# Moving the second gate chunk of a step next to the first, in a hybrid attention decoder step on one core

## The chip, the core and the metric

The program runs on one core of a Trainium2 chip. Its time is device microseconds from the first to the last instruction of one execution, with what lies around it. TensorE is called PE, VectorE DVE, ScalarE ACT, GpSimd POOL and SyncE SP, as the profile does. Each engine takes its own instructions in the order in which they are written and waits on semaphores that the others raise; nothing reorders them at run time, and this kernel has no scheduler: the order is the order of the Python code in the block of each engine.

## The reference

Two decoder layers are computed for 256 prompt positions and 8 sample positions (264 columns). Cut to what matters here:

```python
def token_mixer(x, pos, past_kv, win_buf, gla_s0, p):
    z = x @ p['w_in']
    q, kv6, nsa_g, gq, gk, gv, g_lr, g_r, mg = jnp.split(z, SPLIT_POINTS, axis=-1)
    ...
    o_nsa = g[..., 0:1] * o_cmp + g[..., 1:2] * o_sel + g[..., 2:3] * o_win
    ...
    o_gla, gla_s = gla_chunked(gq, gk, gv, log_a, gla_s0)
    ...
    a = o_nsa.reshape(B, T, NSA_HEADS * HEAD_DIM) @ p['w_nsa_up']
    c = o_gla.reshape(B, T, GLA_HEADS * GLA_DV) @ p['w_gla_up']
    m_a, m_c = jnp.split(mg, 2, axis=-1)
    y = (jax.nn.sigmoid(m_a) * a + jax.nn.sigmoid(m_c) * c) @ p['w_out']
```

The merge gates `mg` are 2048 of the columns of `x @ w_in`: 16 chunks of 128. They need nothing but `x` and their weights, and are wanted only at the end of the mixer, so the kernel uses them to fill the attention stage.

## The kernel before, in words

All activations lie transposed, features on partitions and the 264 positions along the free side. A product in nearly full precision is made of three fast products: ACT rounds the weights to a high part, DVE subtracts to get a low part, and PE adds high x high, high x low and low x high (lines 669, 670 and 671 of the program). One gate chunk is `gate_chunk(e)`, 8 blocks of the contraction by 3 products, 24 matmuls of 128x264; e runs from 0 to 27, and 12 to 27 are the 16 merge-gate chunks. For each e there are four pieces of work on three engines:

- ACT: `split_gate_hi(e)` rounds the weights (line 1198), as soon as they have landed and ACT comes to it.
- DVE: `split_gate_lo(e)` subtracts (line 1546), after the rounding.
- PE: `gate_chunk(e)` waits for the semaphore `gate_lo_d` that the subtraction raises, and for a free one of the two `acc` banks.
- ACT: `gate_sigmoid(i)` with i = e - 12 reads the bank and makes the sigmoid with three activations (lines 1189, 1259, 1260).

The stage in question is a loop over k = 0 to 8 in each of the two layers, written out once for PE, once for ACT and once for DVE. A step k has two units (heads) of window and selected attention. PE writes the scores (line 839), DVE masks them and finds the maximum (`unit_max`, lines 1716 to 1718), ACT takes the exponential (`unit_exp`, lines 1284 and 1286), DVE scales (`unit_prob`, lines 1725 to 1728), and one step later PE transposes (`prob_tr`, line 609), DVE copies (`prob_in`, line 1742) and PE multiplies by the values (`values`, lines 861 and 867). Between these each step has a piece of other work, which this text calls the side work: logarithmic decays, sample attention, the linear-attention scores, states and outputs. It goes from PE to DVE and ACT and partly back.

In this text the chunk 2k + 14 of a step is its even chunk, 2k + 15 its odd chunk. The order in a step k from 1 to 5 was:

- PE: scores, transposes, even chunk, values, side work, odd chunk.
- DVE: `unit_max` twice, `prob_in` twice, `unit_prob` twice, the subtraction for the odd chunk, side work, the subtraction for the even chunk of the next step.
- ACT: `unit_exp` twice, sigmoid of the even chunk, copy of the values (`pair_out`, line 1353), side work, rounding for the next even chunk, sigmoid of the odd chunk, rounding for the next odd chunk.

At steps 2 and 5 DVE also has `gla_factors` between `prob_in` and `unit_prob`. In step 0 the subtractions for chunks 14 and 15 both stand ahead of the loop. The weights come in tiles of 256 columns through a ring of four buffers that SP fills; SP waits for the last product that used a buffer. Banks of `tr` and `sc` (two of each) go in a fixed order of names, and each product waits until its bank has been read.

Of the kernel before, what the change touches and what calls it, by code (L numbers as in the profile page):

```python
# [101 lines left out]
def build(nc, A, O):  # L102
# [18 lines left out]
    def slot_of(l, t):  # L121

        return (l * TILES + t) % RING

    def gate_tile(e):

        return T_GLA + e // 2 if e < 12 else T_MG + (e - 12) // 2

    def gate_name(e):

        return f"gla{e}" if e < 8 else f"gr{e - 8}" if e < 12 else f"mg{e - 12}"
# [14 lines left out]
    with ExitStack() as ctx:  # L146
# [38 lines left out]
        def gate_hi(e):  # L185

            if e < 22:
                a = (0 if e < 12 else 8 * NT) + 4 * NT * (e % 2)
                flat = mg_flat[:, a:a + 1024]
            else:  # L190
                flat = v1_flat[:, 1024 * (e % 2):1024 * (e % 2) + 1024]
            return flat.rearrange("p (k n) -> p k n", k=KD)
# [409 lines left out]
        def _(pe):  # L602
# [27 lines left out]
            for l in range(LAYERS):  # L630
                def wait(sem_, value):

                    pe.wait_ge(sem_, value)
# [29 lines left out]
                def split_chunk(name, w, n, hi, lo, k0=0, kn=KD, first=True, last=True):  # L663

                    bank = acc.bank(name)
                    if first:
                        wait(acc.done, acc.free(l, name))
                    for k in range(kn):
                        mm(bank[:, 0:NT], w[0](k0 + k, n), hi(k0 + k), start=(first and k == 0), stop=False)  # L669
                        mm(bank[:, 0:NT], w[0](k0 + k, n), lo(k0 + k), start=False, stop=False)  # L670
                        ins = mm(bank[:, 0:NT], w[1](k0 + k, n), hi(k0 + k), start=False, stop=(last and k == kn - 1))  # L671
                    if last:
                        ins.then_inc(acc.ready, 1)
                    return ins
# [14 lines left out]
                def gate_chunk(e):  # L689

                    name, n = gate_name(e), e % 2
                    hi, lo = gate_hi(e), wlo[slot_of(l, gate_tile(e))]
                    wait(gate_lo_d.sem, gate_lo_d.at(l, e + 1))
                    split_chunk(name, ((lambda k, _: hi[:, k, :]), (lambda k, _: lo[:, k, 128 * n:128 * n + 128])), n,
                                lambda k: x_hi[:, k, :], lambda k: x_lo[:, k, :])
# [137 lines left out]
                def scores(p):  # L833

                    t, c = p // 4, p % 4
                    bs = [take(sc, f"sc{2 * p + g}") for g in range(2)]
                    for br in range(2):
                        for g in range(2):
                            ins = mm(bs[g][:, 256 * br:256 * br + 128 * (t + 1)], qR[64 * g:64 * g + 64, c, 128 * t:128 * t + 128],
                                     kvT[64 * g:64 * g + 64, 2 + 2 * br, 0:128 * (t + 1)], start=True, stop=True)  # L840
                            if br == 1:
                                ins.then_inc(sc.ready, 1)

                def prob_tr(u):
                    t = u // 8
                    wait(u_prob.sem, u_prob.at(l, u + 1))
                    b = take(tb, f"pt{u}")
                    for br in range(2):
                        for kb in range(t + 1):
                            n = br * (t + 1) + kb  # L850
                            ins = tr(b[:, 128 * n:128 * n + 128], PS[:, u % 2, br, 128 * kb:128 * kb + 128], 0, 128)
                    ins.then_inc(tb.ready, 1)
# [17 lines left out]
                def compressed_tr(t):  # L870
                    wait(c_prob.sem, c_prob.at(l, t + 1))
                    for a in range(2):
                        b = take(tb, f"pc{t}{a}")
                        for i in range(4):
                            ins = tr(b[0:NWIN, 128 * i:128 * i + 128], CS[:, t, 4 * a + i, :], 0, 128)
                        ins.then_inc(tb.ready, 1)
# [144 lines left out]
                for k in range(9):  # L1021
                    if k < 8:
                        scores(k)
                    if k == 5:
                        compressed_tr(1)
                    if k >= 1:
                        prob_tr(2 * k - 2)
                        prob_tr(2 * k - 1)
                    if k < 8:
                        gate_chunk(2 * k + 14 if k < 7 else 27)  # L1030
                    if 1 <= k < 8:
                        values(k - 1)
                    if k == 0:
                        log_decays()
                        compressed_tr(0)
                    elif k == 1:
                        sample_probs()
                        sample_decays()
                        decays(0)
                    elif k == 2:  # L1040
                        gla_scores(0)
                        sample_values()
                    elif k == 3:
                        sample_rows_tr()
                        gla_update(0, 0)
                        gla_update(0, 1)
                    elif k == 4:
                        gla_values(0)
                        decays(1)
                    elif k == 5:  # L1050
                        head_squares(0)
                        gla_scores(1)
                    elif k == 6:
                        gla_update(1, 0)
                    elif k == 7:
                        sample_output()
                        gla_values(1)
                        gla_update(1, 1)
                        sample_output_tr()
                    elif k == 8:  # L1060
                        head_squares(1)
                        values(7)
                    if k in updates_at:
                        sample_update(updates_at[k])
                    if k < 6:
                        gate_chunk(2 * k + 15)
                head_squares(2)


# [64 lines left out]
        def _(act):  # L1134
# [43 lines left out]
            for l in range(LAYERS):  # L1178
# [8 lines left out]
                def evac(name, dst, func=ACT.Copy, m=128, **kw):  # L1187
                    act.wait_ge(acc.ready, acc.filled(l, name))
                    A_(dst, acc.bank(name)[0:m, 0:NT], func, **kw).then_inc(acc.done, 1)  # L1189
# [64 lines left out]
                def gate_sigmoid(i):  # L1254

                    m = mgT[:, i, :]
                    evac(f"mg{i}", m, ACT.Exp, scale=-1.0)
                    act.wait_ge(acc.done, acc.emptied(l, f"mg{i}"))
                    link(A_(m, m, ACT.Ln, bias=1.0))
                    A_(m, m, ACT.Exp, scale=-1.0).then_inc(mg_sig.sem, 1)  # L1260
# [94 lines left out]
                for k in range(9):  # L1355
                    if k < 8:
                        unit_exp(2 * k)
                        unit_exp(2 * k + 1)
                    if k < 8:
                        gate_sigmoid(2 * k + 2 if k < 7 else 15)  # L1360
                    if 1 <= k < 8:
                        pair_out(k - 1)
                    if k == 0:
                        log_decays()
                    elif k == 1:
                        act.wait_ge(tb.done, tb.emptied(l, "elas"))
                        A_(ela[:, :, :], ela[:, :, :], ACT.Exp, scale=1.0 / TAU).then_inc(ela_d.sem, 1)
                        decays(0)
                        decays_after(0)
                    elif k == 2:  # L1370
                        sample_values()
                    elif k == 4:
                        rms_squares(0)
                        decays(1)
                        decays_after(1)
                    elif k == 5:
                        rms_scale(0)
                    elif k == 7:
                        sample_outputs()
                        rms_squares(1)  # L1380
                    elif k == 8:
                        rms_scale(1)
                        rms_squares(2)
                        pair_out(7)
                    if 2 * k + 16 < GATES:
                        split_gate_hi(2 * k + 16)
                    if k < 6:
                        gate_sigmoid(2 * k + 3)
                    if 2 * k + 17 < GATES:
                        split_gate_hi(2 * k + 17)  # L1390
                rms_scale(2)
# [666 lines left out]
```

## Time and profile before

| | |
|---|---|
| median of 3 runs | 1065.38 us (1062.21 to 1066.46) |
| profiled execution, its own time | 1063.36 us |
| span of the profiled execution | 1061.6 us, mean granted TensorE clock 0.946 |
| PE busy | 946.1 us (89%) |
| DVE busy | 674.9 us (64%) |
| ACT busy | 498.4 us (47%) |
| POOL busy | 130.5 us (12%) |

The profiled execution lies 1.76 us above its span and 2.02 us below the median. Granted clock 1.0 is 2.4 GHz and 0.5 is 1.2 GHz. PE busy counts pipelined matmuls, so it is no measure of how full PE is.

### The profile page before, as it was taken

What the parts mean: (1) busy time and instruction counts of PE and PEld (TensorE: products, weight loads), DVE (VectorE), ACT (ScalarE), POOL (GpSimd) and SP (SyncE); (2) the same over time, 40 slices, a digit from 0 to 9 for tenths busy, and PEclk for the clock granted to TensorE, in tenths of its full rate; (3) what the DMA queues carried; (4) which work ended last, traced back from release to release, by engine and by line L of the source; (5) the groups of instructions that cost most, each with busy time, mean ns of one, the idle gap of its engine ahead of it and who ended that gap; (6) DMA issues with size and microseconds to landing.
All of it is one profiled execution on the core that took longest, in us unless ns stands there. A gap on an engine that the chain in (4) does not pass through costs nothing.

```text
span 1061.6 us, 18689 instructions
## 1 busy us (share of the span) xinstructions
PE 946.1 (89%) x7535; PEld 871.2 (82%) x7535; DVE 674.9 (64%) x1271; ACT 498.4 (47%) x982; POOL 130.5 (12%) x196
## 2 busy tenths in 40 slices
PE   2899898989897999999979899898989799999992
PEld 1878787877796999999878787787869699999991
DVE  6457668668677676544464766776867766754434
ACT  3522335545556666443452233455456565643422
POOL 5001700000103000001230162000010400000111
PEclk7899998999998999999979999899999899999996
DMA  9486851221453565555747595222235445655521
GB/s 245 119 228 166 223 185 61 81 80 51 114 160 119 161 197 169 190 179 179 193 120 209 167 227 196 69 88 68 60 89 176 138 137 181 193 167 196 169 70 41
DMA packets 159225, 155.55 MB, mean 147 GB/s; under 512 B 21283, under 2 KB 154755, under 8 KB 159075
## 3 DMA queue, kind: packets, MB, share of 16 engines
q1 hardware_dynamic: 155634, 142.44, 45.7%
q0 software_dynamic: 3504, 11.91, 3.7%
q8 instruction: 60, 0.98, 0.4%
q14 instruction: 27, 0.21, 0.1%
HBM read 149.27 MB, written 9.24 MB: 149 GB/s over the span
## 4 chain that ended last, share of the span: by engine, by line
PE 62%; DVE 17%; issue 15%; ACT 3%; POOL 1%; DMA 0%; SPq 0%; DVEq 0%; ACTq 0%; POOLq 0%
PE acc L669 14%; PE acc L670 14%; PE acc L671 13%; PE tr L609 3%; PE sc L794 3%; PE acc L646 2%; DVE wlo L1546 2%; PE acc L683 1%; DVE st L1717 1%; DVE wlo L1501 1%; DVE BIG L1617 1%; PE acc L684 1%; PE acc L685 1%; POOL onT L591 1%; PE sc L767 1%
## 5 line engine op out<-in xcount | busy, mean ns | idle before, releaser
L1501 DVE TENSOR_TENSOR wlo<-wt,whi 128x1024 fp32r<-128x1024 f32 x176 | 213.4, 1249 | 112.7 <-ACT whi L1152 111.2
L1152 ACT ACTIVATE whi<-wt 128x1024 fp32r<-128x1024 f32 x176 | 176.7, 1048 | 94.7 <-PE acc L671 72.0
L669 PE MATMUL acc<-big_parts,whi 128*128 128x264 f32 x704 | 200.7, 285 | 1.1 <-DVE wlo L1501 0.7
L670 PE MATMUL acc<-big_parts,whi 128*128 128x264 f32 x704 | 199.6, 283 | 0.0
L671 PE MATMUL acc<-big_parts,wlo 128*128 128x264 f32 x704 | 199.4, 283 | 0.0
L671 PE MATMUL acc<-x_parts,wlo 128*128 128x264 f32 x576 | 168.7, 293 | 0.0
L669 PE MATMUL acc<-h_parts,whi 128*128 128x264 f32 x480 | 136.3, 284 | 0.4 <-ACT onT L1189 0.4
L670 PE MATMUL acc<-h_parts,whi 128*128 128x264 f32 x480 | 136.0, 283 | 0.0
L671 PE MATMUL acc<-h_parts,wlo 128*128 128x264 f32 x480 | 135.9, 283 | 0.0
L669 PEld LDWEIGHTS acc<-big_parts,whi 128*128 128x128 f32 x704 | 132.6, 188 | 2.3 <-DVE wlo L1501 1.5
L670 PEld LDWEIGHTS acc<-big_parts,whi 128*128 128x128 f32 x704 | 132.6, 188 | 0.1
L671 PEld LDWEIGHTS acc<-big_parts,wlo 128*128 128x128 f32 x704 | 132.1, 188 | 0.0
L669 PE MATMUL acc<-x_parts,h_parts 128*128 128x264 f32 x352 | 108.0, 307 | 9.5 <-DVE wlo L1546 9.5
L671 PEld LDWEIGHTS acc<-x_parts,wlo 128*128 128x128 f32 x576 | 113.7, 197 | 0.0
L670 PE MATMUL acc<-x_parts,h_parts 128*128 128x264 f32 x352 | 103.1, 293 | 0.0
L1189 ACT ACTIVATE onT<-acc 128x264 f32<-128x264 f32 x96 | 37.4, 390 | 125.2 <-PE acc L671 115.3
L669 PEld LDWEIGHTS acc<-h_parts,whi 128*128 128x128 f32 x480 | 90.4, 188 | 0.8 <-issue 0.8
L670 PEld LDWEIGHTS acc<-h_parts,whi 128*128 128x128 f32 x480 | 90.5, 188 | 0.0
L671 PEld LDWEIGHTS acc<-h_parts,wlo 128*128 128x128 f32 x480 | 90.0, 187 | 0.0
L669 PEld LDWEIGHTS acc<-x_parts,h_parts 128*128 128x128 f32 x352 | 70.0, 199 | 12.0 <-DVE wlo L1546 11.0
L1546 DVE TENSOR_TENSOR wlo<-wt,h_parts 128x1024 fp32r<-128x1024 f32 x44 | 53.4, 1222 | 39.2 <-ACT h_parts L1198 39.2
L1189 ACT ACTIVATE BIG<-acc 128x264 f32<-128x264 f32 x68 | 26.2, 389 | 109.3 <-PE acc L671 99.9
(315 smaller groups left out, 1747.8 us busy)
## 6 DMA issues: line engine op xcount, KB each, us to landing
wt<-in_mlp_w SPq DMA_DIRECT2D x64, 1024.0 KB, 5.3
wt<-in_w_in SPq DMA_DIRECT2D x34, 1024.0 KB, 5.4
wt<-in_w_out SPq DMA_DIRECT2D x8, 1024.0 KB, 5.2
BIG<-in_cache_nsa_kv SPq DMA_DIRECT2D x24, 256.0 KB, 4.9
wt<-in_w_in SPq DMA_DIRECT2D x16, 256.0 KB, 4.6
wt<-in_w_nsa_up SPq DMA_DIRECT2D x16, 256.0 KB, 3.9
wt<-in_w_gla_up SPq DMA_DIRECT2D x8, 512.0 KB, 4.9
out_win_kv_sample<-in_cache_win_kv POOLq DMA_DIRECT2D x2, 2040.0 KB, 12.9
```

The costliest lines, as they stand in the source:

```text
L591: nc.gpsimd.tensor_tensor(dst, src[:, 0, :] if c == 1 else dst, src[:, c, :], ALU.add).then_inc(ln_sum.sem, 1)
L609: return nc.tensor.transpose(out, in_, cst[p0:p0 + np_, C_ID + p0:C_ID + p0 + np_])
L646: ins = mm(bank[0:m, 0:NT], w(k, n), mv(k), start=(first and k == 0), stop=(last and k == kn - 1))
L669: mm(bank[:, 0:NT], w[0](k0 + k, n), hi(k0 + k), start=(first and k == 0), stop=False)
L670: mm(bank[:, 0:NT], w[0](k0 + k, n), lo(k0 + k), start=False, stop=False)
L671: ins = mm(bank[:, 0:NT], w[1](k0 + k, n), hi(k0 + k), start=False, stop=(last and k == kn - 1))
L683: mm(o, w[0](k, n), hi(k), start=(k == 0), stop=False)
L794: mm(b[:, 0:270], wk, rows, start=(lp == 0), stop=(lp == 15))
L1152: A_(whi[hi_buf(t)][:, 4 * a:4 * a + 4, :], wt[slot_of(l, t)][:, 1024 * a:1024 * a + 1024].rearrange("p (k n) -> p k n", k=4), ACT.Copy).t ...
L1189: A_(dst, acc.bank(name)[0:m, 0:NT], func, **kw).then_inc(acc.done, 1)
L1501: V.tensor_tensor(wlo[slot_of(l, t)][:, 4 * a:4 * a + 4, :], wt[slot_of(l, t)][:, 1024 * a:1024 * a + 1024].rearrange("p (k n) -> p k n", ...
L1546: V.tensor_tensor(wlo[slot_of(l, t)][:, :, cols], wt[slot_of(l, t)][:, :].rearrange("p (k n) -> p k n", k=KD)[:, :, cols], gate_hi(e), ALU ...
```

## The change

In steps 0 to 5 the odd chunk moves on PE from the end of the step, behind the side work, to just behind the even chunk, ahead of the values. On ACT its sigmoid moves with it: from between the two roundings to just behind the sigmoid of the even chunk, so that the two roundings now stand together at the end of the step. DVE's order, SP's and POOL's are what they were; no instruction is added or taken away.

```diff
@@ PE, loop over k @@
                     if k < 8:
                         gate_chunk(2 * k + 14 if k < 7 else 27)
+                    if k < 6:
+                        gate_chunk(2 * k + 15)
                     if 1 <= k < 8:
                         values(k - 1)
@@
                     if k in updates_at:
                         sample_update(updates_at[k])
-                    if k < 6:
-                        gate_chunk(2 * k + 15)
                 head_squares(2)
@@ ACT, loop over k @@
                     if k < 8:
                         gate_sigmoid(2 * k + 2 if k < 7 else 15)
+                    if k < 6:
+                        gate_sigmoid(2 * k + 3)
                     if 1 <= k < 8:
                         pair_out(k - 1)
@@
                     if 2 * k + 16 < GATES:
                         split_gate_hi(2 * k + 16)
-                    if k < 6:
-                        gate_sigmoid(2 * k + 3)
                     if 2 * k + 17 < GATES:
                         split_gate_hi(2 * k + 17)
```

**PE in step 2, behind the even chunk 18.** Before, the last product of chunk 18 (first row) is followed by the values (lines 861, 867), the linear-attention scores (line 953) and the sample values (line 901); `acc0` and `acc1` are the two gate banks, `tr`, `sc` and `o` the other pairs:

```order
L671 MATMUL acc1<-x_parts,wlo0 128x264
L861 MATMUL o1<-cv 64x128 [waits tr_done,o_done]
L861 MATMUL o1<-cv 64x128
L867 MATMUL o1<-PT,BIG 64x128 x4
L953 MATMUL tr0<-BIG 128x128 [waits tr_done,g_q]
L953 MATMUL tr0<-BIG 128x128
L953 MATMUL tr1<-BIG 128x128 [waits tr_done]
L953 MATMUL tr1<-BIG 128x128
L901 MATMUL o0<-BIG,Pn 32x128 [waits tr_done,o_done,val_copied,val_in]
```

At the same place in the changed program, again with the last products of chunk 18 in bank `acc1`:

```order
L670 MATMUL acc1<-x_parts,h_parts 128x264
L671 MATMUL acc1<-x_parts,wlo0 128x264
L669 MATMUL acc0<-x_parts,h_parts 128x264 [waits acc_done,gate_lo_d]
L670 MATMUL acc0<-x_parts,h_parts 128x264
L671 MATMUL acc0<-x_parts,wlo0 128x264
```

What stands behind chunk 18 is now the wait of chunk 19 for its subtraction on DVE, and the values and all side work of the step are queued behind it.

**PE at the end of step 2, from the end of the sample values (lines 904, 906).** Before, chunk 19 comes here:

```order
L904 MATMUL o0<-Vs,PTs 32x128 x16
L906 MATMUL o0<-cv,PTcs 32x128 x4
L669 MATMUL acc0<-x_parts,h_parts 128x264 [waits acc_done,gate_lo_d]
L670 MATMUL acc0<-x_parts,h_parts 128x264
L671 MATMUL acc0<-x_parts,wlo0 128x264
```

In the changed program the scores of step 3 (line 839), its transposes and chunk 20 (last row) come here:

```order
L904 MATMUL o0<-Vs,PTs 32x128 x16
L906 MATMUL o0<-cv,PTcs 32x128 x4
L839 MATMUL sc0<-BIG 128x128 [waits sc_done]
L839 MATMUL sc1<-BIG 128x128
L839 MATMUL sc0<-BIG 128x128
L839 MATMUL sc1<-BIG 128x128
L609 MATMUL tr0<-cst,PS 128x128 [waits tr_done,u_prob]
L609 MATMUL tr0<-cst,PS 128x128
L609 MATMUL tr1<-cst,PS 128x128 [waits tr_done,u_prob]
L609 MATMUL tr1<-cst,PS 128x128
L669 MATMUL acc1<-x_parts,h_parts 128x264 [waits acc_done,gate_lo_d]
```

Between the last side product and chunk 20 there stood a chunk, the scores and the transposes; now there stand the scores and the transposes.

**DVE in steps 2 and 3, in both programs.** From the end of `unit_prob` of step 2: the subtraction for chunk 19 (first row of line 1546), the side work, the subtraction for chunk 20, and the first instruction of `unit_max` of step 3:

```order
L1727 TENSOR_SCALAR PS<-PS,st 128x128 [waits dve_link]
L1728 TENSOR_SCALAR PS<-PS,st 128x128 [waits dve_link]
L1546 TENSOR_TENSOR wlo0<-wt0,h_parts 128x8x128 [waits gate_hi_d]
L1814 TENSOR_TENSOR BIG<-tr0,cst 128x2x128 [waits tr_ready]
L1814 TENSOR_TENSOR BIG<-tr1,cst 128x2x128 [waits tr_ready]
L1779 TENSOR_SCALAR BIG<-BIG,cst 8x256 x2
L1546 TENSOR_TENSOR wlo1<-wt1,h_parts 128x8x128 [waits gate_hi_d]
L1716 TENSOR_TENSOR sc0<-sc0,cst 128x2x128 [waits sc_ready]
L1717 TENSOR_REDUCE st<-sc0 128x2 [waits dve_link]
```

Nothing moved here: the subtraction for the odd chunk still stands behind all of `unit_max`, `prob_in` and `unit_prob` of its step.

## Rows read from the trace of the kernel before

**Rows 1.** Windows: the loop, in layer 0 and layer 1 (window, length, busy us, clock).

```profile
core 0: us, PE busy (x) PEld busy (x) DVE busy (x) ACT busy (x) POOL busy (x), PEclk, DMA share, GB/s
164.87:277.30 112.43, 97.75 (x929) 82.34 (x930) 82.80 (x232) 57.42 (x156) 4.00 (x6) 0.94 0.27 74
672.08:785.30 113.22, 98.34 (x929) 83.01 (x930) 83.03 (x232) 57.36 (x156) 4.00 (x6) 0.94 0.27 73
```

**Rows 2.** Timeline of PE, layer 0 (start us, us, operation, count, idle before and releaser).

```profile
168.45 0.59 PE L669 MATMUL acc<-x_parts,h_parts 128*128 128x264 f32 x1 [2.35 <-DVE wlo L1546]
...
180.84 0.39 PE L669 MATMUL acc<-x_parts,h_parts 128*128 128x264 f32 x1 [0.80 <-DVE wlo L1546]
...
183.94 0.43 PE L861 MATMUL o<-cv 15*64 15x128 f32 x4
...
187.13 0.26 PE L609 MATMUL tr<-cst,xla 8*128 8x8 f32 x2 [1.40 <-DVE PTcs L1761]
187.31 1.13 PE L943 MATMUL sc<-cst,xla 128*128 128x256 f32 x4
...
237.35 1.23 PE L609 MATMUL tr<-cst,PS 128*128 128x128 f32 x8 [2.41 <-DVE cv L1735]
...
264.31 0.43 PE L861 MATMUL o<-cv 15*64 15x128 f32 x4 [1.58 <-DVE PT L1742]
```

**Rows 3.** Timeline of DVE, layer 0: subtraction for chunk 17, first `unit_max` of step 6.

```profile
185.18 1.22 DVE L1546 TENSOR_TENSOR wlo<-wt,h_parts 128x1024 fp32r<-128x1024 f32 x1
...
250.45 0.43 DVE L1716 TENSOR_TENSOR sc<-sc,cst 128x256 f32<-128x256 f32 x1 [1.39 <-PE sc L839]
```

**Rows 4.** Windows, steps 1 to 5: from `unit_max` to the odd chunk's subtraction.

```profile
180.71:185.18 4.47, 4.34 (x40) 3.85 (x41) 4.12 (x17) 3.07 (x12) 0.00 (x0) 1.00 0.59 206
194.03:200.24 6.21, 6.09 (x82) 5.22 (x86) 5.76 (x20) 4.37 (x15) 0.00 (x0) 1.00 0.55 169
206.79:211.28 4.49, 4.49 (x41) 4.01 (x42) 4.14 (x16) 3.91 (x14) 0.00 (x0) 1.00 0.78 241
220.42:225.71 5.29, 4.62 (x41) 4.08 (x42) 4.94 (x16) 4.52 (x14) 0.00 (x0) 1.00 0.73 198
233.99:243.03 9.04, 6.63 (x61) 5.63 (x61) 8.37 (x23) 4.48 (x14) 0.00 (x0) 1.00 0.44 116
```

**Rows 5.** Windows, steps 2 to 5: from the values to the odd chunk.

```profile
197.41:202.93 5.52, 5.40 (x134) 3.88 (x133) 4.95 (x16) 1.40 (x4) 0.00 (x0) 1.00 0.08 23
210.17:214.60 4.43, 3.57 (x47) 2.48 (x46) 3.69 (x13) 2.35 (x5) 0.00 (x0) 1.00 0.11 36
223.85:229.72 5.87, 5.20 (x52) 4.02 (x51) 3.33 (x9) 3.86 (x14) 0.00 (x0) 1.00 0.19 63
241.40:246.18 4.78, 4.19 (x47) 2.75 (x47) 3.71 (x11) 3.71 (x7) 0.00 (x0) 1.00 0.00 0
```

**Rows 6.** Timeline of ACT, layer 0: rounding for chunk 18.

```profile
189.99 1.04 ACT L1198 ACTIVATE h_parts<-wt 128x1024 fp32r<-128x1024 f32 x1
```

**Rows 7.** Windows, steps 2 to 5: odd chunk's start to the end of the next subtraction.

```profile
202.93:205.66 2.73, 2.73 (x26) 2.73 (x23) 1.23 (x1) 1.33 (x2) 0.00 (x0) 1.00 0.00 0
214.60:217.60 3.00, 3.00 (x19) 3.00 (x18) 2.77 (x7) 0.00 (x0) 0.00 (x0) 0.69 0.00 0
229.72:232.60 2.88, 2.88 (x25) 2.88 (x24) 2.76 (x7) 1.29 (x3) 0.00 (x0) 1.00 0.00 0
246.18:249.06 2.88, 2.88 (x25) 2.88 (x24) 2.77 (x7) 0.07 (x1) 0.00 (x0) 1.00 0.02 6
```

**Rows 8.** Windows: single chunks, 14, 17 and 24 of layer 0, 14 and 24 of layer 1.

```profile
168.45:172.88 4.43, 4.43 (x25) 4.29 (x25) 4.12 (x13) 1.62 (x8) 0.00 (x0) 0.67 0.00 0
188.61:193.28 4.67, 4.67 (x26) 4.44 (x25) 1.65 (x2) 2.35 (x5) 0.00 (x0) 0.65 0.01 4
238.33:241.40 3.07, 3.07 (x27) 2.93 (x26) 2.90 (x9) 1.67 (x8) 0.00 (x0) 1.00 0.04 13
675.67:680.70 5.03, 5.03 (x25) 4.89 (x25) 4.68 (x15) 1.61 (x8) 0.00 (x0) 0.57 0.00 0
744.78:749.40 4.62, 4.62 (x27) 4.48 (x25) 4.30 (x14) 1.67 (x8) 0.00 (x0) 0.63 0.06 21
```

## What was predicted before the changed kernel ran

> **What bounds the stage now.** I read four things in turn: windows over the loop in both layers, the timeline of PE there, the timeline of DVE, and windows cut at the places where the moved chunks start and end. The loop takes 112.43 us in layer 0 and 113.22 in layer 1; PE is busy 97.75 us of the first, DVE 82.80 and ACT 57.42 [rows 1]. So PE carries the end, with 14.7 us of waits (112.43 - 97.75), and DVE has little to spare. What the reader should see is who releases PE: DVE each time, by a subtraction (2.35 us at chunk 14, 0.80 at chunk 16), a copy (1.40, 2.41) or a transposed probability (1.58) [rows 2]. From the first `unit_max` of a step to the subtraction for its odd chunk DVE works almost without a gap: busy 4.12 us of 4.47, 5.76 of 6.21, 4.14 of 4.49, 4.94 of 5.29 and 8.37 of 9.04 in steps 1 to 5 [rows 4]. In the same stretches PE runs the even chunk, the values and side work. The side work is what PE does while DVE makes the odd chunk's subtraction, and the odd chunk is what PE does while ACT and DVE finish the side work and the next even chunk's subtraction: from the odd chunk's start to the end of that subtraction pass 2.73, 3.00, 2.88 and 2.88 us [rows 7], about the length of a chunk, 3.10 (183.94 - 180.84) [rows 2].
>
> **What the change does, part by part.** It adds no instruction. It takes both covers away: behind the even chunk stands a wait for the odd subtraction, and behind the side work there is no chunk to fill PE. I follow layer 0 from chunk to chunk.
>
> Step 0. Both subtractions are done ahead of the loop, so chunk 15 starts at once. But the log-decay products now stand behind it, and with them DVE's copies, ACT's logarithms, the rounding and the subtraction for chunk 16. PE already waited 0.80 us for that subtraction [rows 2], so its whole delay shows: chunk 16 starts a chunk later, **+3.10**.
>
> Steps 1 to 5, one formula. Let T be the start of the even chunk. Before, the first `unit_max` stood 0.13 us ahead of it (180.71 [rows 4] against 180.84 [rows 2]). The odd subtraction takes 1.22 us [rows 3] and PE follows it by 0.05 us, the hand-over that I take everywhere. So the odd chunk starts at T - 0.13 + body + 1.22 + 0.05 = T + body + 1.14, with the body from rows 4; then come the odd chunk (3.10), the side work, and the lag to the end of the next subtraction plus 0.05.
>
> - Step 1: 4.47 + 1.14 + 3.10; from the values (183.94) to the decay products (187.31) 3.37 [rows 2], of which I take off 0.85. The wait of 1.40 in it is for copies that stood on DVE behind the odd subtraction, which is now done by then: up to its 1.22 could vanish, or nothing. The lag from the decay products is 189.99 + 1.04 - 187.31 = 3.72 [rows 2, 6] for ACT's rounding, which still follows the exponentials of those products, then 1.22 and two hand-overs, 0.08. Together 16.25.
> - Step 2: 6.21 + 1.14 + 3.10 + 5.52 + 2.73 + 0.05 = 18.75 [rows 4, 5, 7].
> - Step 3: 4.49 + 1.14 + 3.10 + 3.57 + 3.00 + 0.05 = 15.35. Of the side work's 4.43 I take PE's busy 3.57 [rows 5]: its wait is again for a copy that stood behind the odd subtraction.
> - Step 4: 5.29 + 1.14 + 3.10 + 5.87 + 2.88 + 0.05 = 18.33. Here the wait in the side work stays, since it is for ACT's copy of the values, which stands behind a sigmoid in both programs.
> - Step 5: 9.04 + 1.14 + 3.10 + 4.78 + 2.88 + 0.05 = 20.99. Its body holds the wait of 2.41 us for DVE's copies [rows 2], unchanged.
>
> The sum is 89.67 us from chunk 16 to the first `unit_max` of step 6. Before, the same path took 69.74: 180.84 [rows 2] to 250.45 [rows 3], plus the 0.13. That is +19.93, with step 0 **+23.0 us per layer**. From there DVE sets the pace to the end (PE waits 1.58 us for it at 264.31 [rows 2]), so nothing is given back. Layer 1's loop is alike within 0.8 us [rows 1]: **+46.0 us** in all.
>
> Of this the waits at the odd chunks are body + 1.14 - 3.10 in steps 1 to 4: 2.51, 4.25, 2.53 and 3.33 us. In step 5 it is 243.03 + 1.22 + 0.05 - 241.40 = 2.90 [rows 4, 8]. That is 15.5 us a layer; the rest is the uncovered lag.
>
> The moved sigmoids: three short activations come earlier on ACT, and `pair_out`, the side work's activations and the next rounding queue behind them. They are hidden, because those inputs come from PE behind the odd chunk anyway; if not, each of ten steps pays at most one rounding, 1.04 us [rows 6], 10.4 in all, which I put in the upper end. SP, POOL and every DMA issue stay in place; SP's weight loads wait for the same chunks, which come later together with their readers.
>
> **The clock.** The terms above are at the full clock: PEclk is 1.00 in all of rows 4 and 5. A chunk that falls into a stretch at 1.2 GHz is dearer: chunk 17 took 4.67 us at a granted 0.65 [rows 8] against 3.10, so 1.57 more; chunk 14 of layer 1 took 5.03 [rows 8], so 1.93 more. When? PE waited 2.35 us ahead of chunk 14 and 2.41 ahead of the transposes before chunk 24 [rows 2]; of these four chunks in two layers three ran slow, and chunk 24 of layer 0 did not (3.07) [rows 8]. The ten new waits of 2.5 to 4.3 us are at least as long, and the chunk behind each is on the path. I take three in four, 7.5 x 1.57 = **+11.8 us**; the ends are 0 and 10 x 1.93 = 19.3. The even chunks may be slow too, hidden under the wait that follows them.
>
> The Trainium skill bears on this. Its page Perfetto Trace Analysis (Matmul Optimizations) says that the matmul engine scales power with use, so that matmuls should run back to back in batches: that would speak for the two chunks side by side, and is the fourth rival. The same page (Optimization Strategy) says that a kernel with several regimes may gain from interleaving them, which speaks against the change; the trace agrees with this one, since the side work covers 2.5 to 4.3 us of DVE's work a step.
>
> **Sum.** 1063.36 (the profiled execution's own time; its span is 1061.6, the median of the runs 2.02 us above it) + 46.0 + 11.8 = **1121 us**.
>
> **Rivals.** Half a per cent, 5.3 us, is about what a measurement of this kernel can tell from no change.
>
> 1. Half of it is absorbed. Only the waits at the odd chunks cost: 2 x 15.5 = 31.0 us, 1094. For it: side work done at once could let ACT and DVE prepare the next even subtraction under the scores and transposes. Against it: the lags of rows 7 start at the last side product, and before they filled a chunk's length. New waits might also swallow old ones, but those are 14.7 us a layer, so at least 23.0 - 14.7 = 8.3 a layer stays: 1080. I give 1080 to 1105.
> 2. The clock stays low through most of the stage: all ten odd chunks at 1.93 and the roundings late, 1063.4 + 46.0 + 19.3 + 10.4 = 1139. For it: PE now stands still twice a step. Against it: a slow stretch ends in a chunk, as in chunks 14, 17 and 24 (granted 0.57 to 0.67, not 0.50) [rows 8].
> 3. It does nothing: the odd subtraction is ready when the even chunk ends. This needs body + 1.14 at most 3.10; the shortest body, 4.47 [rows 4], is 2.51 us too long, and DVE's order did not move.
> 4. Faster. With no wait between, the pairs hold the clock up, and the slow stretches at chunks 17 and 21 of layer 0 and 24 of layer 1 (granted 0.65, 0.69 and 0.63) [rows 7, 8] go: 3 x 1.57 = 4.7 us, 1058.7, just short of half a per cent; a fourth would carry it over. It decides from the same point as rival 3, a body of at most 1.96 us, so rows 4 speak against it in every step.
>
> **Chances and range.** The forecast, 1104 to 1135: 0.80. Rival 1: 0.11. Rival 2: 0.05. Rivals 3 and 4: 0.02 each. The lower end is no slow chunk at all (1109), less 5 for the waits of 1.40, 0.86 (4.43 - 3.57) and the like that may vanish further in two layers; the upper end is all ten slow at 1.93 (1129) and half of the 10.4 of late roundings. The range holds 8 in 10. Slower by over 0.5%: 0.96; within: 0.02; faster: 0.02.
>
> **What would show it.** In the changed profile PE should wait for the subtraction (line 1546) at ten odd chunks, 2.5 to 4.3 us each and longest in step 2, and again 1 to 4 us ahead of the even chunks 16 to 26; DVE should have waits at the side work that it did not have; the loop windows should be some 135 to 142 us, and PE's mean clock lower. All time outside the loops should be as before. The prediction is wrong if the waits at the odd chunks are there but the even subtractions come no later after the scores than before (rival 1), if the odd chunks run at full clock throughout (1109), or if DVE had slack in its bodies that its busy time does not show.

## The result and the profile after

The changed kernel took 1124.17 us (median of 3 runs, 1123.86 to 1126.07) against 1065.38: ratio 1.0557 [1.0523, 1.0592], 58.8 us more. The forecast was 1121 us, its range 1104 to 1135. The profiled execution took 1123.86 us, its span 1122.1; the mean granted clock fell from 0.946 to 0.935.

The page of after, busy time by engine over the whole span:

```profile
span 1122.1 us, 18689 instructions
...
PE 967.5 (86%) x7535; PEld 888.6 (79%) x7535; DVE 675.0 (60%) x1271; ACT 499.4 (45%) x982; POOL 130.6 (12%) x196
```

DVE, ACT and POOL do what they did, to within 1 us. PE is busy 21.4 us longer with the same work (946.1 before), and 39.1 of the span's 60.5 us more are time in which it does nothing.

Windows of after: the loop in both layers, then single chunks and stretches, which are named below (window, length, busy us and count of each engine, clock):

```profile
core 0: us, PE busy (x) PEld busy (x) DVE busy (x) ACT busy (x) POOL busy (x), PEclk, DMA share, GB/s
165.16:307.24 142.08, 108.48 (x929) 91.13 (x930) 82.69 (x232) 57.70 (x156) 4.01 (x6) 0.87 0.21 59
702.78:846.55 143.77, 109.02 (x930) 91.47 (x930) 82.88 (x232) 57.69 (x156) 4.01 (x6) 0.86 0.21 57
...
190.52:193.67 3.15, 3.15 (x25) 3.01 (x24) 0.00 (x0) 1.24 (x3) 0.00 (x0) 0.98 0.00 0
...
208.47:214.04 5.57, 5.57 (x24) 5.34 (x24) 0.00 (x0) 0.00 (x0) 0.00 (x0) 0.50 0.00 0
...
228.02:232.67 4.65, 4.65 (x24) 4.51 (x24) 0.00 (x0) 0.00 (x0) 0.00 (x0) 0.63 0.01 4
245.75:250.19 4.44, 4.44 (x25) 4.30 (x25) 0.00 (x0) 0.00 (x0) 0.00 (x0) 0.67 0.00 0
269.71:272.82 3.11, 3.11 (x24) 2.97 (x25) 0.00 (x0) 0.00 (x0) 0.00 (x0) 1.00 0.00 0
...
258.85:268.44 9.59, 5.57 (x32) 5.36 (x32) 8.45 (x24) 2.55 (x10) 0.00 (x0) 0.82 0.00 0
...
831.95:836.03 4.08, 4.08 (x52) 3.10 (x52) 1.77 (x7) 1.12 (x3) 0.00 (x0) 0.58 0.91 253
```

The first two rows answer to [rows 1]: +29.65 us in layer 0 and +30.55 in layer 1, together 60.2 of the span's 60.5. Outside the loops the net is 0.3 us. The next five are the odd chunks 17, 19, 21, 23 and 25 of layer 0: two at full speed, three slow, and in the slow ones DVE and ACT have nothing to do, since they wait for PE in their turn.

Timeline of PE in after, layer 0, steps 0 to 6 (start us, us, operation, count, idle before and releaser):

```profile
168.75 0.59 PE L669 MATMUL acc<-x_parts,h_parts 128*128 128x264 f32 x1 [2.36 <-DVE wlo L1546]
...
184.91 0.59 PE L669 MATMUL acc<-x_parts,h_parts 128*128 128x264 f32 x1 [3.50 <-DVE wlo L1546]
...
198.71 0.46 PE L839 MATMUL sc<-BIG 64*128 64x128 f32 x3 [0.97 <-ACT BIG L1314]
...
201.13 0.59 PE L669 MATMUL acc<-x_parts,h_parts 128*128 128x264 f32 x1 [1.11 <-DVE wlo L1546]
...
208.47 0.59 PE L669 MATMUL acc<-x_parts,h_parts 128*128 128x264 f32 x1 [2.74 <-DVE wlo L1546]
...
222.39 0.39 PE L669 MATMUL acc<-x_parts,h_parts 128*128 128x264 f32 x1 [1.48 <-DVE wlo L1546]
...
228.02 0.45 PE L669 MATMUL acc<-x_parts,h_parts 128*128 128x264 f32 x1 [2.45 <-DVE wlo L1546]
...
239.32 0.39 PE L669 MATMUL acc<-x_parts,whi 128*128 128x264 f32 x1 [1.14 <-DVE wlo L1546]
...
245.75 0.59 PE L669 MATMUL acc<-x_parts,whi 128*128 128x264 f32 x1 [3.26 <-DVE wlo L1546]
...
262.19 0.30 PE L609 MATMUL tr<-cst,PS 128*128 128x128 f32 x1 [3.86 <-DVE cv L1735]
...
269.71 0.39 PE L669 MATMUL acc<-x_parts,whi 128*128 128x264 f32 x1 [1.95 <-DVE wlo L1546]
...
280.53 0.39 PE L669 MATMUL acc<-x_parts,whi 128*128 128x264 f32 x1 [0.77 <-DVE wlo L1546]
```

Set beside [rows 2]: the wait ahead of chunk 14 was there before (2.35 us), and of the later chunks of these steps one waited, chunk 16 for 0.80 us. Here chunk 16 waits 3.50, and from then on every chunk to chunk 26 does, even and odd in turn, but for 17 and 24, all for the subtraction of line 1546. The two chunks of a step are next to each other in the code and 5.61 to 7.34 us apart in time. Chunk 17 shows no wait, because chunk 16 ran slow for as long as the wait would have lasted.

Timeline of DVE in after: the subtraction for chunk 18, the end of `unit_prob` with the subtraction for chunk 19 directly behind it, the side work's first instruction, and the subtraction for chunk 20:

```profile
199.85 1.22 DVE L1546 TENSOR_TENSOR wlo<-wt,h_parts 128x1024 fp32r<-128x1024 f32 x1 [1.64 <-ACT h_parts L1198]
...
206.99 0.29 DVE L1728 TENSOR_SCALAR PS<-PS,st 128x128 f32<-128x128 f32 x1
207.19 1.22 DVE L1546 TENSOR_TENSOR wlo<-wt,h_parts 128x1024 fp32r<-128x1024 f32 x1
215.98 0.76 DVE L1814 TENSOR_TENSOR BIG<-tr,cst 128x256 f32<-128x256 f32 x2 [7.56 <-PE tr L953]
...
221.12 1.22 DVE L1546 TENSOR_TENSOR wlo<-wt,h_parts 128x1024 fp32r<-128x1024 f32 x1 [3.87 <-ACT h_parts L1198]
```

Timeline of ACT in after: its last piece of the side work of step 2, and the roundings for chunks 20 and 21:

```profile
219.75 0.38 ACT L1292 ACTIVATE PTs<-o 128x256 f32<-128x256 f32 x1 [4.13 <-PE o L906]
220.03 1.99 ACT L1198 ACTIVATE h_parts<-wt 128x1024 fp32r<-128x1024 f32 x2
```

Timeline of DVE before, the subtractions for chunks 18 and 20:

```profile
191.06 1.23 DVE L1546 TENSOR_TENSOR wlo<-wt,h_parts 128x1024 fp32r<-128x1024 f32 x1 [1.43 <-ACT h_parts L1198]
...
204.43 1.23 DVE L1546 TENSOR_TENSOR wlo<-wt,h_parts 128x1024 fp32r<-128x1024 f32 x1 [1.79 <-ACT h_parts L1198]
```

The even subtractions wait 1.64 and 3.87 us for ACT's rounding. They waited before too, 1.43 and 1.79 us, but then PE ran the odd chunk meanwhile. ACT's rounding stands behind side work whose products PE could only make behind the odd chunk; it starts with no idle time behind that side work, so the weights were not late there. DVE's wait of 7.56 us for the side work's products is new. So the wait goes round: PE waits for DVE at the odd chunk, DVE for ACT and ACT for PE in the side work, and PE for DVE again at the next even chunk.

### The profile page after: what moved, and what is told of

Its sections match the earlier page's. It is cut to its first block, busy times and chain, and to the rows that moved or that the text cites. A ratio compares the mean times of both kernels' runs of the same rounds, so it can differ in the third digit from the quotient of the medians.

```text
span 1122.1 us, 18689 instructions
## 1 busy us (share of the span) xinstructions
PE 967.5 (86%) x7535; PEld 888.6 (79%) x7535; DVE 675.0 (60%) x1271; ACT 499.4 (45%) x982; POOL 130.6 (12%) x196
## 4 chain that ended last, share of the span: by engine, by line
PE 58%; DVE 18%; issue 15%; ACT 3%; SPq 2%; DMA 2%; POOL 1%; ACTq 0%; DVEq 0%; POOLq 0%
PE acc L669 14%; PE acc L670 13%; PE acc L671 13%; DVE wlo L1546 3%; PE sc L794 3%; PE tr L609 3%; PE acc L646 2%; PE acc L683 1%; DVE st L1717 1%; DVE wlo L1501 1%; PE acc L684 1%; DMA PS<-in_cache_win_kv 1%; PE acc L685 1%; POOL onT L591 1%; SPq L449 1%
## 5 line engine op out<-in xcount | busy, mean ns | idle before, releaser
L671 PE MATMUL acc<-x_parts,wlo 128*128 128x264 f32 x576 | 174.9, 304 | 0.0
L669 PE MATMUL acc<-x_parts,h_parts 128*128 128x264 f32 x352 | 112.3, 319 | 32.4 <-DVE wlo L1546 32.4
L671 PEld LDWEIGHTS acc<-x_parts,wlo 128*128 128x128 f32 x576 | 120.4, 209 | 0.0
L670 PE MATMUL acc<-x_parts,h_parts 128*128 128x264 f32 x352 | 107.5, 305 | 0.0
L669 PEld LDWEIGHTS acc<-x_parts,h_parts 128*128 128x128 f32 x352 | 74.5, 212 | 36.3 <-DVE wlo L1546 36.2
L669 PE MATMUL acc<-x_parts,whi 128*128 128x264 f32 x224 | 69.6, 311 | 18.5 <-DVE wlo L1546 13.6
```

## The experiments

The theory is that PE's queue order alone costs the time: both covers are lost (waits at odd chunks, uncovered lag at even ones), and the clock adds to it. The rivals are ACT's moved sigmoids, absorption, and a clock loss of another size. The kernel before was run beside each of two groups: it took 1065.88 us beside PE's move alone, the odd subtraction early, step 2 alone and the work in the waits, and 1064.21 beside the other four.

**PE's move alone.** The odd chunk moves on PE as in the change; ACT's sigmoid stays in its old place, between the two roundings.

```diff
@@ kernel before: PE, loop over k
                         gate_chunk(2 * k + 14 if k < 7 else 27)
+                    if k < 6:
+                        gate_chunk(2 * k + 15)
...
-                    if k < 6:
-                        gate_chunk(2 * k + 15)
```

> Only PE's chunk is moved; the sigmoid of the odd chunk stays on ACT between the two roundings. Queue theory (the loss is PE standing at the odd subtraction, with all side work behind it): 1124 us within 4, since ACT gets to the sigmoid and the roundings no earlier or later than the side products allow. ACT theory (the loss is that the roundings for the next chunks stand behind one more sigmoid): most of the loss goes, 1065 to 1080.

Measured: 1127.53 us (1125.44 to 1130.24, 4 runs), ratio 1.0582 [1.0550, 1.0614]. Even and odd chunk start 5.61, 7.34, 5.63, 6.43 and 6.07 us apart in layer 0, as after. PE's order alone makes the whole loss, and the sigmoid's move adds none, as forecast. Whether it gives 3 us back can't be told: the intervals overlap.

**The odd subtraction early.** On the changed kernel DVE makes the subtraction for the odd chunk of the next step right behind the one for its even chunk.

```diff
@@ kernel after: DVE, loop over k
-                    if 1 <= k and 2 * k + 15 < GATES:
-                        split_gate_lo(2 * k + 15)
...
                         split_gate_lo(2 * k + 16)
+                    if 2 * k + 17 < GATES:
+                        split_gate_lo(2 * k + 17)
```

> The changed kernel, but DVE makes the subtraction for the odd chunk of the next step right behind that for its even chunk, ahead of the maxima, copies and scalings. Queue theory: the waits at the odd chunks (15.5 us a layer) go, 1124 - 31 = 1093, and with them the slow clock behind most of them, some 8 us: 1085, between 1078 and 1095. It stays above 1065 because the side work still has no chunk to cover its way through ACT and DVE. Absorption theory (only the uncovered side work costs, and the odd waits are swallowed elsewhere): 1124 within 5.

Measured: 1090.53 us (1087.92 to 1092.58), ratio 1.0243 [1.0218, 1.0268]: 33.6 us under the changed kernel, where the waits at the odd chunks were put at 31.0. Timeline of PE in this kernel, chunk 17 and chunk 18:

```profile
189.83 0.28 PE L669 MATMUL acc<-x_parts,h_parts 128*128 128x264 f32 x1
...
200.29 0.39 PE L669 MATMUL acc<-x_parts,h_parts 128*128 128x264 f32 x1 [1.11 <-DVE wlo L1546]
```

Chunk 17 starts with no wait, and every odd chunk takes 3.0 us. The waits ahead of the even chunks stay: 1.11 us here as in after. The gain is not 31.0 and 11.4 (the slow odd chunks, below) together, since five even chunks now run slow with nothing behind them to hide it (5.18, 4.39, 5.32, 4.36 and 3.90 us, 7.7 over 3.10 in all). The pairs really are back to back here, and the kernel is still 24.7 us slower than before. Less the 7.7 that is 17.0, near the 15.0 (46.0 - 31.0) that was worked out for the second cover, the chunk that used to stand between side work and scores. The Trainium skill, Perfetto Trace Analysis (Matmul Optimizations), advises back-to-back batches of matmuls: as to the odd chunks' clock the trace agrees, and as to the time of this kernel it does not.

**Step 2 alone.** PE's and ACT's move in k = 2 only.

```diff
@@ kernel before: PE; ACT's gate_sigmoid(2 * k + 3) likewise
+                    if k in (2,):
+                        gate_chunk(2 * k + 15)
...
-                    if k < 6:
+                    if k < 6 and k not in (2,):
                         gate_chunk(2 * k + 15)
```

> The move on PE and ACT in step 2 alone, in both layers. Queue theory: from chunk 18 to chunk 20 step 2 took 12.76 us before (207.10 - 194.34) and takes 18.75, so 6.0 us a layer, and up to 1.6 to 2.5 more a layer for a slow chunk 19: 1077 to 1082. Absorption theory (later waits shrink by what this one costs): 1065 to 1069.

Measured: 1079.08 us (1078.64 to 1080.28), ratio 1.0132 [1.0108, 1.0155], 13.2 us more. Timeline of PE and window of chunk 19 in layer 0:

```profile
198.46 0.59 PE L669 MATMUL acc<-x_parts,h_parts 128*128 128x264 f32 x1 [4.04 <-DVE wlo L1550]
```

```profile
198.46:204.04 5.58, 5.58 (x24) 5.34 (x25) 0.00 (x0) 0.00 (x0) 0.00 (x0) 0.50 0.00 0
```

One moved chunk shows each part: a wait of 4.04 us at chunk 19 (forecast 4.25; the subtraction is line 1550 in this kernel), the chunk itself at 1.2 GHz from end to end, and 1.48 us ahead of chunk 20.

**Step 0 alone.** The same edit with k = 0.

> The move on PE and ACT in step 0 alone, in both layers; no wait for the odd subtraction is in it, since chunk 15 has it done ahead of the loop. Queue theory: the log-decay products start a chunk later and chunk 16 with them, 3.10 us a layer: 1071 to 1073, less up to 1.5 a layer where the later waits have room. If only the waits at odd chunks cost: 1065 to 1067.

Measured: 1074.11 us (1070.92 to 1075.06, 5 runs), ratio 1.0077 [1.0053, 1.0102]: 9.9 us more, above what was expected. From chunk 14 to chunk 16 pass 15.43 us against 12.39 before (168.45 to 180.84 [rows 2]), 3.04 more, as worked out. What was missing is chunk 16 itself. Timeline of PE and window of it:

```profile
183.95 0.59 PE L669 MATMUL acc<-x_parts,h_parts 128*128 128x264 f32 x1 [3.49 <-DVE wlo L1550]
```

```profile
183.95:189.22 5.27, 5.27 (x24) 5.13 (x24) 4.92 (x17) 1.61 (x8) 0.00 (x0) 0.54 0.00 0
```

It follows a wait of 3.49 us and takes 5.27 us at a clock of 0.54, and in layer 1 5.58 us, against 3.10. Of these 4.65 us only 2.6 reach the start of chunk 17: it stands 8.99 and 9.30 us behind that of chunk 16, before 7.77 and 7.92, since PE's wait for the side work's copies shrank from 1.40 us [rows 2] to 0.54, and from 1.63 to 0.54 in layer 1. Chunk 17 itself, now at 3.19 us in layer 0 and not 4.67 [rows 8], gives 1.5 back. Step 3, where the order is the old one, adds 3.1: the products of line 995 ahead of chunk 21 took 1.97 and 1.93 us and not 1.09 and 1.19, and chunk 21 5.02 and 5.36 and not 4.65 and 4.50. Chunk 24 of layer 1, fast here, gives 1.5 back again. From chunk 14 to chunk 26 that makes 8.8 us in the two layers, of the 10.7 between the two profiled spans; the rest lies elsewhere and was not followed up. So the forecast 6.2 us are there, and what came on top is mostly where slow stretches fell, not one cause. In layer 0 of the full change the slow chunk 16 is hidden, because chunk 17 has to wait anyway.

**Work in the waits.** On the changed kernel PE makes products that nobody reads ahead of the odd chunks of steps 1 to 5, in their bank, which the chunk's first product then overwrites. No work is left out.

```diff
@@ kernel after: PE, ahead of the odd chunk
+                    if 1 <= k < 6:
+                        b = take(acc, gate_name(2 * k + 15))
+                        for i in range((0, 20, 34, 20, 26, 22)[k]):
+                            mm(b[:, 0:NT], x_hi[:, i % KD, 0:128], x_hi[:, i % KD, :], start=True, stop=True)
```

> The changed kernel with idle work for PE in the wait ahead of the odd chunks of steps 1 to 5: 20, 34, 20, 26 and 22 matmuls of 128x264 into the bank that the odd chunk then overwrites, a little less than each wait at 0.12 us a matmul. The result is not touched. It changes no wait of any engine, only what PE does in it. Clock theory (a share of the loss is odd chunks at 1.2 GHz because PE stood still): the odd chunks run at full clock and the time falls by 8 to 14 us, to 1110 to 1116. If the clock is not what makes them slow, or the filling work overruns the wait: 1124 or more.

Measured: 1119.74 us (1118.22 to 1120.6), ratio 1.0513 [1.0489, 1.0537]. Windows of this kernel, layer 0: chunk 16, the filling products, then chunks 17, 19, 21, 23 and 25:

```profile
185.47:189.87 4.40, 4.40 (x24) 4.40 (x25) 4.05 (x17) 1.62 (x8) 0.00 (x0) 0.65 0.00 0
189.87:192.29 2.42, 2.42 (x22) 2.42 (x21) 1.16 (x2) 1.24 (x3) 0.00 (x0) 1.00 0.00 0
192.29:195.30 3.01, 3.01 (x26) 2.87 (x25) 0.00 (x0) 0.00 (x0) 0.00 (x0) 1.00 0.02 5
210.09:213.19 3.10, 3.10 (x24) 2.96 (x25) 0.00 (x0) 0.00 (x0) 0.00 (x0) 1.00 0.00 0
226.94:230.05 3.11, 3.11 (x25) 2.97 (x25) 0.00 (x0) 0.00 (x0) 0.00 (x0) 1.00 0.00 0
243.13:246.23 3.10, 3.10 (x25) 2.96 (x25) 0.00 (x0) 0.00 (x0) 0.00 (x0) 1.00 0.00 0
267.19:270.19 3.00, 3.00 (x26) 2.86 (x24) 0.00 (x0) 0.00 (x0) 0.00 (x0) 1.00 0.00 0
```

All ten odd chunks run at 2.4 GHz. The time fell by only 4.4 us, less than expected, and the two ratios' intervals still touch, though the runs do not (1118.22 to 1120.6 and 1123.86 to 1126.07). The main reason is that the filling was too long in steps 1 and 5: even and odd chunk start 6.82 and 7.37 us apart in layer 0 (after: 5.61 and 6.08), 6.82 and 7.36 in layer 1 (after: 5.84 and 6.17), 4.7 us in all. Without this, by estimate, the profiled execution (1118.22) would stand at 1113.5, 10.3 us below that of after.

**Less of it.** The counts (0, 8, 34, 20, 26, 10) in place of (0, 20, 34, 20, 26, 22).

> The filling work again, but 8, 34, 20, 26 and 10 matmuls in steps 1 to 5: in the run before, the 20 and 22 of steps 1 and 5 overran, because the even chunk there runs slow and eats the wait (chunk 17 of layer 0 started 6.82 us behind chunk 16, chunk 25 7.37 behind chunk 24, where the changed kernel has 5.61 and 6.08). Clock theory: the five odd chunks of a layer stay at full clock and the overrun of about 2.5 us a layer goes: 1113 to 1116. If the clock is not what is won back: 1119 or more.

Measured: 1116.6 us (1113.63 to 1118.83), ratio 1.0480 [1.0448, 1.0511], just above what was expected. The ten odd chunks take 3.00 to 3.12 us again. It overruns too, elsewhere: chunks 16, 20 and 22 of layer 0 ran slow in this execution (5.29, 4.53, 4.98 us), the filling queued behind them, and the starts lie 6.27, 6.95 and 8.12 us apart, not 5.61, 5.63 and 6.43; with 6.68 for 5.84 in layer 1 that is 4.5 us. Less this, again by estimate, the profiled execution of 1116.79 is 11.6 us below that of after. The interval of this ratio lies wholly below that of after.

**Subtractions ahead of what waits for them.** Nothing of the change is in these two; they turn its lesson round. First, on the kernel before, DVE makes the subtractions for chunks 14 and 15 earlier: the first ahead of the copies of the compressed keys, the second behind those of the compressed values.

```diff
@@ kernel before: DVE, ahead of the loop
+                split_gate_lo(14)
                 b = tr_in("kcmp")
...
+                split_gate_lo(15)
...
-                split_gate_lo(14)
-                split_gate_lo(15)
```

> The kernel before with its own order on PE and ACT; on DVE the subtractions for chunks 14 and 15 stand in the gaps ahead of the compressed softmax (before the copy of the compressed keys, behind the copies of the compressed values) and no longer right ahead of the first maxima. If DVE's order is what holds PE there, the wait of 2.35 us ahead of chunk 14 goes in each layer and step 0 starts that much earlier: 1060 to 1062. If the softmax chain behind them is late by the same time instead: 1065.

Measured: 1059.86 us (1055.7 to 1062.46, 9 runs), ratio 0.9956 [0.9937, 0.9975]. The wait of 2.35 us ahead of chunk 14 [rows 2] is gone in both layers, 4.7 us, and the time is 4.35 us less, a little more than expected.

Second, in steps 1 and 3 the odd subtraction also moves down on DVE, behind the copies that PE's side work waited for (`PTcs` in step 1 [rows 2], the sample rows in step 3) and, in step 3, one copy of the state.

```diff
@@ the kernel just above: DVE, loop over k
-                    if 1 <= k and 2 * k + 15 < GATES:
+                    if 1 <= k and k not in (1, 3) and 2 * k + 15 < GATES:
                         split_gate_lo(2 * k + 15)
...
                         sample_probs_in()
+                        split_gate_lo(17)
...
                         state(0, 0)
+                        split_gate_lo(21)
                         state(0, 1)
```

> As early_subtractions, and the subtractions for chunks 17 and 21 on DVE stand behind the first copies of the side work of steps 1 and 3, which PE waits for (1.40 and 0.86 us before). Queue theory turned round: the odd chunk at the end of the step leaves the subtraction time, so 0.85 and 0.86 us a layer are won, and with the shorter waits some of the slow stretches at chunks 17 and 21 (1.57 us each): 1053 to 1058. If the subtraction is then late for the odd chunk: 1060 or more.

Measured: 1052.76 us (1051.27 to 1053.51, 6 runs), ratio 0.9879 [0.9859, 0.9900]: faster than both kernels, 7.1 us under the one it started from and just under what was expected. Windows of chunks 14, 17, 21 and 24 of layer 0:

```profile
168.14:172.71 4.57, 4.57 (x27) 4.43 (x25) 4.16 (x17) 1.62 (x8) 0.00 (x0) 0.64 0.00 0
187.49:190.69 3.20, 3.20 (x27) 3.04 (x25) 1.11 (x2) 2.42 (x6) 0.00 (x0) 1.00 0.00 0
211.24:214.36 3.12, 3.12 (x27) 2.98 (x25) 3.12 (x9) 0.00 (x0) 0.00 (x0) 1.00 0.00 0
233.78:237.98 4.20, 4.20 (x27) 4.06 (x25) 3.67 (x13) 1.46 (x7) 0.00 (x0) 0.71 0.00 0
```

Chunk 17 took 4.67 us before [rows 8] and chunk 21 4.65; here they take 3.20 and 3.12, 3.0 us less in layer 0. PE's wait for `PTcs` is 0.54 us in both layers (before 1.40 and 1.63), and that of 0.86 us in step 3 is gone. From chunk 14 to chunk 26 pass 79.63 and 79.58 us, in the kernel it started from 82.71 and 83.04: 6.5 us of the 7.1. Chunk 14 is slow as before although its wait is gone, so the wait right ahead of it was not its cause, or not the only one.

## Why the prediction was right

**The sum.** The loops grew by 60.2 us (29.65 + 30.55). The forecast was 46.0 for the order and 11.8 for the clock. Measured are 11.4 for the six slow odd chunks, below; with the 46.0 as forecast 2.8 remain, which were not in the sum. In layer 0 they are 1.26: chunk 14 slower (0.7) and the body of step 5 at 9.59 us instead of 9.04. In layer 1 they are about 1.5: 1.6 come from values at a clock of 0.58 behind the last chunk (4.08 us at 831.95; the same stretch took 2.47 before), where the order did not change, and the rest nearly cancels, with a chunk 14 that was 0.6 faster than before among it. The 46.0 are not the order's price at full clock throughout: the path before held slow chunks of its own, 17 (4.67 us) and 21 (4.65) in layer 0, 21 (4.50) and 24 (4.62) in layer 1, and what their going gave back is inside them.

**Step 0.** Forecast +3.10 for the way from chunk 14 to chunk 16, measured 16.16 against 12.39 in layer 0: 3.01 for the chunk and 0.76 for a slower chunk 14. In layer 1 it is 15.39 against 12.99, with that faster chunk 14.

**Steps 1 to 5.** From even chunk to odd chunk the formula gave 5.61, 7.35, 5.63 and 6.43 us for steps 1 to 4; measured are 5.61, 7.34, 5.63 and 6.43 in layer 0, and in layer 1 5.84 (DVE's body of step 1 took 4.70 us there and not 4.47), 7.34, 5.62 and 6.42. So DVE's bodies of steps 1 to 4 are nearly what they were, and had no slack that their busy time hid. The whole steps were put at 16.25, 18.75, 15.35, 18.33 and 20.99; measured are 16.22, 21.26, 16.93, 19.64 and 21.57. Less the slow chunks 19, 21 and 23 (2.47, 1.55, 1.34 over 3.10) the second to fourth are 18.79, 15.38 and 18.30. The side work's waits fell as costed: that of 1.40 us is now 0.54, so 0.86 of it vanished (0.85 was taken off), that of step 3 is gone and that of step 4 stayed, 0.65 us.

**The waits** at odd chunks were put at 2.51, 4.25, 2.53, 3.33 and 2.90. The trace shows 0, 2.74, 2.45, 3.26 and 1.95 in layer 0: less wherever a slow even chunk filled part of the wait. The starts show that nothing was gained by it. So two signs came out weaker than foretold: nine odd chunks of ten show a wait, not ten, and chunk 24 shows none in either layer. A third overshot: the loops took 142.08 and 143.77 us, put at 135 to 142.

**The clock** was the mis-sized term, in both its factors, and they cancelled; that the total came within 3 us is in that part luck. Forecast: 7.5 slow chunks of ten at 1.57 us, 11.8. Measured: chunks 19, 21 and 23 in both layers, six of ten, at 2.47, 1.55, 1.34, 2.21, 1.32 and 2.48 over 3.10, a mean of 1.9, 11.4. The slowest chunk of [rows 8] took 5.03 us at 0.57; here the slowest take 5.57 and 5.58, at 0.50. The estimates from the two filled kernels, 10.3 and 11.6, are of this size.

**The rivals.** Absorption (1080 to 1105) fell: the waits of 1.1 to 3.5 us ahead of even chunks are the uncovered lag, and with the waits at the odd chunks taken away 24.7 us remain. Low clock all through (1139) fell with four odd chunks at 3.1 us. That it does nothing, or is faster, fell with the distance of 5.61 us and more between the two starts.

## What to carry to other kernels

On an engine that takes its queue in order, ask of an instruction that you move not only whether the engine has work for it, but who makes its input and what that engine does until then; here the length of DVE's bodies told the starts of four odd chunks of layer 0 to 0.01 us. Work without dependences is worth most where others are still busy: put side by side, two such pieces wait for each other's inputs and leave two gaps. Where the engine that is waited for has a choice, order its work by who waits; moving four subtractions a layer on DVE gave 1.2%.

## What the runs showed of the hardware

- Products that nobody reads, put into a wait, made the kernel faster: with the longer filling PE was busy 982.9 us instead of 967.5, and the time fell by 4.4 us, with the shorter by 7.6, since the chunk behind ran at 2.4 GHz (3.0 to 3.1 us) and not at a granted 0.50 to 0.67.
- A wait right ahead of a chunk does not decide its clock alone. Chunk 20 follows a wait of 1.48 us in after and takes 3.1 us; chunk 25 follows one of 1.95 and takes 3.1; chunk 14 of the last kernel follows none and takes 4.57. What decides it among these was not tried.
- A slow chunk costs what the next wait behind it leaves of it. Chunk 16 of layer 0 took 5.61 us in the full change, and chunk 17 started where the formula for a fast one had it. With the odd subtraction early it took 5.18, chunk 17 followed directly, and its start was late by all of the 2.1 us over 3.1. With step 0 alone it took 5.27, with side work ready behind it, and 1.2 us reached chunk 17; a wait in that side work took up 0.86.
